# Gathering the first half of the token slots by row numbers, with blank slots zeroed on chip

### What does this kernel compute?

```python
xn = rms_norm(x, norm1_w)
q_m, k_m, v_m, o_m, i_m, f_m, q_a, k_a, v_a, g_m, g_a = split(xn @ w_in)
h_m = rms_norm(mlstm(silu(conv(q_m)), silu(conv(k_m)), v_m, i_m, f_m)) * sigmoid(o_m)
h_a = sliding_window_attention(q_a, k_a, v_a, sinks)   # chunks of 64, window 128
y = sigmoid(g_m) * (h_m @ w_proj_m) + sigmoid(g_a) * (h_a @ w_proj_a)
x = x + y @ w_out
x = x + peer(rms_norm(x, norm2_w))   # 8 heads x 16 experts: rows of expert_u and expert_v
```

### What was edited?

The load of the first half of `xs` by the SyncE queue is taken out. In its place VectorE sets that half to zero, and the GpSimd queue gathers rows of the same `x_seq` into it by row numbers. The numbers are made on chip: `slot_row` holds 256 + 2p + n for partition p and half n; a product of the `valid` row (1 for a slot with a token, 0 for a blank one) with a row of ones turns the flags to one per partition, and VectorE subtracts 256 where the flag is 1. The number is then the slot's row in `x_seq`, or 256 and above for a blank slot, which `bounds_check` skips. The second half is loaded as before, now as the first transfer of its queue. `x_seq` keeps its zero rows and its layout.

```diff
+        x_rows = x_seq.rearrange("p n d -> (p n) d")
+        slot_row, x_idx = stat[:, 13:15], mst[:, 0, 0:2].bitcast(U32)
...
         def _(sp):
-            for n in range(2):
-                sp.dma_start(xs[:, n, :], x_seq[:, n, :]).then_inc(x_in[n], 16)
+            sp.dma_start(xs[:, 1, :], x_seq[:, 1, :]).then_inc(x_in[1], 16)
...
             pool.memset(eps_t[:], EPS).then_inc(eps_set, 1)
+            pool.iota(slot_row, [[1, 2]], base=2 * P, channel_multiplier=2, allow_small_or_imprecise_dtypes=True).then_inc(slot_set, 1)
...
+            pool.wait_ge(x_rows_set, 1)
+            for n in (0,):
+                pool.wait_ge(x_blank, 1)
+                pool.indirect_dma_start(
+                    out=xs[:, n, :], out_offset=None, in_=x_rows,
+                    in_offset=bass.IndirectOffsetOnAxis(ap=x_idx[:, n:n + 1], axis=0),
+                    bounds_check=2 * P - 1, oob_is_err=False
+                ).then_inc(x_in[n], 16)
             pool.dma_start(wg[:], w_if).then_inc(wg_in, 16)
...
             pe.wait_ge(ones_set, 1)
+            for n in range(2):
+                mm = pe.matmul(PS[:, 1, 2 * n:2 * n + 2], valid[0:1, n * P:(n + 1) * P], ones[0:1, 0:2], start=True, stop=True)
+            mm.then_inc(valid_mm, 1)
...
+            dve.memset(xs[:, 0, :], 0.0).then_inc(x_blank, 1)
+            dve.wait_ge(slot_set, 1)
+            dve.wait_ge(valid_mm, 1)
+            dve.scalar_tensor_tensor(x_idx, PS[:, 1, 0:4].rearrange("p (n c) -> p n c", c=2)[:, :, 0], -2.0 * P, slot_row, ALU.mult, ALU.add
+                                     ).then_inc(x_rows_set, 1)
             dve.wait_ge(half_mm, 1)
```

More of the change, by code:

```diff
@@ L300, in block_program @@
         x_in = [sem(f"x_in{i}") for i in range(2)]
+        slot_set, valid_mm, x_blank, x_rows_set = sem("slot_set"), sem("valid_mm"), sem("x_blank"), sem("x_rows_set")
         masks_mm, masks_set, ones_set, half_mm, near_set = (
```

### What did one profiled run look like?

The page is one execution under the profiler, slowest core; times in us unless marked ns, Lnnn a source line. Parts: engine busy times, 40 slices in busy tenths (PEclk is TensorE's granted clock), DMA queues, the critical chain, the costliest instruction groups (busy, mean ns, idle before and its releaser), DMA issues.

```text
span 706.5 us, 8724 instructions; the slowest of 8 cores (698.0 to 706.5 us)
## 1 busy us (share of the span) xinstructions
PE 584.1 (83%) x2968; PEld 399.8 (57%) x2968; DVE 592.6 (84%) x893; ACT 451.4 (64%) x629; POOL 118.3 (17%) x98
## 2 busy tenths in 40 slices
PE   1699899999878989999797997989849789756185
PEld 1567688778656656679774554433426665336120
DVE  3999798898898999899868887889798989859950
ACT  2887977686857978989776876777746771013000
POOL 1000000010010000000010000001055477258740
PEclk9999999999989999999987998999969857789579
DMA  8999999999999999999999999999999999999996
GB/s 256 338 327 345 343 343 344 319 337 348 340 337 325 323 346 338 340 349 329 346 334 342 349 331 342 339 340 345 339 329 328 337 331 320 334 332 344 345 332 251
DMA packets 34219, 235.20 MB, mean 333 GB/s; under 512 B 5391, under 2 KB 5407, under 8 KB 5607
## 3 DMA queue, kind: packets, MB, share of 16 engines
q1 hardware_dynamic: 24048, 174.34, 72.9%
q0 software_dynamic: 9968, 60.25, 25.1%
q10 hardware_dynamic: 160, 0.07, 0.1%
HBM read 245.97 MB, written 0.26 MB: 349 GB/s over the span
## 4 chain that ended last, share of the span: by engine, by line
PE 35%; DVE 28%; DMA 22%; issue 7%; ACT 6%; another core or an unknown queue 1%; POOL 0%; POOLq 0%; DVEq 0%; SPq 0%; ACTq 0%
DMA raw<-in_units 14%; DVE wlo L1393 10%; PE PS L891 6%; PE PS L892 5%; DMA raw<-in_expert_u,eidx 3%; PE PS L901 3%; ACT whi L547 3%; PE PS L902 3%; DVE raw L1753 3%; DMA gx<-in_expert_v,vidx 3%; PE PS L946 3%; PE PS L886 2%; PE PS L888 2%; PE PS L887 2%; DVE gx L1753 2%
## 5 line engine op out<-in xcount | busy, mean ns | idle before, releaser
L1393 DVE TENSOR_TENSOR wlo<-raw,whi 128x1024 fp32r<-128x1024 f32 x328 | 389.1, 1231 | 38.1 <-ACT whi L547 20.2
L547 ACT ACTIVATE whi<-raw 128x1024 fp32r<-128x1024 f32 x328 | 333.7, 1054 | 102.0 <-DMA raw<-in_units 31.2
L891 PE MATMUL PS<-whi,xt 128*128 128x512 f32 x288 | 121.4, 422 | 11.9 <-DVE wlo L1393 11.9
L892 PE MATMUL PS<-wlo,xt 128*128 128x512 f32 x288 | 115.3, 400 | 0.0
L891 PEld LDWEIGHTS PS<-whi,xt 128*128 128x128 f32 x288 | 55.2, 192 | 32.3 <-DVE wlo L1393 13.8
L901 PE MATMUL PS<-whi,heads_t 128*64 128x512 f32 x128 | 58.0, 453 | 4.3 <-DVE wlo L1393 4.2
L892 PEld LDWEIGHTS PS<-wlo,xt 128*128 128x128 f32 x288 | 55.3, 192 | 9.1
L902 PE MATMUL PS<-wlo,heads_t 128*64 128x512 f32 x128 | 54.2, 424 | 0.0
L946 PEld LDWEIGHTS PS<-const,ev 128*128 128x128 f32 (+1 forms) x272 | 36.7, 204 | 23.2 <-ACT ev L642 12.5
L946 PE MATMUL PS<-const,ev 64*128 64x32 f32 (+2 forms) x272 | 38.4, 286 | 13.4 <-ACT ev L642 9.3
L464 POOL TENSOR_TENSOR kt<-kt,sig 128x1024 f32<-128x1024 f32 x2 | 6.4, 3180 | 192.3 <-ACT sig L624 192.3
(11 more groups left out here) (409 smaller groups left out, 906.8 us busy)
## 6 DMA issues: line engine op xcount, KB each, us to landing
raw<-in_units SPq DMA_DIRECT2D x164, 1024.0 KB, 12.2
xs<-in_x_seq SPq DMA_DIRECT2D x2, 1024.0 KB, 9.1
raw<-in_expert_u,eidx POOLq DMA_INDIRECT x17
x<-in_x_own POOLq DMA_DIRECT2D x1, 256.0 KB, 8.0
out<-ev SPq DMA_DIRECT2D x1, 256.0 KB, 2.0
raw<-in_expert_v,vidx POOLq DMA_INDIRECT x14
gx<-in_expert_u,eidx POOLq DMA_INDIRECT x9, 18.9
gx<-in_expert_v,vidx POOLq DMA_INDIRECT x9, 18.6
```

The source lines that it names most:

```text
L547: act.activation(whi[:, u % HI, :], raw[:, n % RAW, (u % 2) * HW:(u % 2 + 1) * HW], ACT.Copy).then_inc(hi_made, 1)
L891: pe.matmul(PS[:, b % 2, :], x, vh, start=first, stop=False)
L892: mm = pe.matmul(PS[:, b % 2, :], x, vl, start=False, stop=last)
L1393: dve.tensor_tensor(wlo[:, u % LO, :], raw[:, n % RAW, (u % 2) * HW:(u % 2 + 1) * HW], whi[:, u % HI, :].bitcast(F32), ALU.subtract).then_ ...
```

### How fast was the old version?

| what | value |
|---|---|
| time, median of 3 runs | 708.32 us (707.07 to 709.97) |
| profiled execution: its time | 708.66 us |
| profiled execution: span of the slowest core (core 0) | 706.5 us |
| spans of cores 0 to 7 | 706.5, 698.1, 701.3, 700.4, 700.9, 698.4, 703.2, 698.0 us |
| busy on core 0: PE, DVE, ACT, POOL | 584.1, 592.6, 451.4, 118.3 us |
| moved by core 0's unit queue, by its GpSimd queue | 174.34 MB, 60.25 MB |
| HBM read | 245.97 MB, 349 GB/s over the span |

### Did it help?

The edit cost 0.74% of the run time.

The changed kernel takes 713.08 us (median of 6 runs, 711.39 to 713.82) against 707.46 us of the kernel before in the same runs (706.25 to 709.97): ratio 1.0074, 95% interval 1.0059 to 1.009. It is slower by 0.7%. Its profiled execution took 713.8 us, with a span of 712.1 us on core 7.

What follows compares the result with a forecast made beforehand. The prediction took full DMA engines behind the start as the bound. Core 6, slowest at about 704.5 us, plus 2.2 us above its span made 706.6 us, 1.7 us less than 708.32; 8 chances in 10 between 703.0 and 711.0 us.

Steps and rivals of the forecast that it cites:

- What bounds the kernel: Behind the start the DMA engines are busy 0.97 to 1.00 of the time, at 324 to 337 GB/s.
- how a transfer shares the engines with the unit stream: Cores 6 and 7: gather beside the unit stream, about 6.3 + 2 x 3.1 + 1.5 = 14 us, root at 16.3 us.
- The blank cores: Cores 0 to 3: one megabyte not moved, worth 3.1 us; root 4 us earlier; core 0 from 706.5 to about 703.4 us.
- The start of the gather: Row numbers need head_const (2.93 us), a product and a VectorE step: start near 4.5 us, then descriptors about 1.8 us.
- What a late start costs: Cores 6 and 7: root 1 to 2 us late, carried on by the matmul chain; core 6 from 703.2 to about 704.5 us.
- The strongest other way: Gather takes 18.9 us like the tail's, holds cores 6 and 7 by 8 us: 713 us; slower by over 0.5%: chance 0.16.

### Why was the prediction wrong?

**What bounds the kernel.** The prediction had the DMA engines full behind the start, so that only a few us at the start are at stake. That was right: from 60 to 600 us the DMA share is 0.98 to 1.01 on every core of both kernels.

**The step that failed: how a transfer shares the engines with the unit stream.** The prediction let the gather alternate evenly by bytes with the units, 2 x 3.1 us for its megabyte and 1.5 us around it, landed at about 14 us on cores 6 and 7. It landed at 19.2 and 19.7 us, 13.6 and 13.4 us after its issue. With the unit stream held back the same gather took 6.1 us on core 6 and, with every row skipped, 2.3 us on core 0; beside the stream 13.6 and 9.7 us. So 7.4 to 7.5 us of waiting come on top on these two cores (5.9 to 8.5 us over all eight) whether the gather moves a megabyte or nothing, where even sharing would have added about 3 us to the full one and nearly nothing to the empty one. During the 13.4 us on core 7 the engines moved 300 GB/s, 4.0 MB; the gather's megabyte was a quarter of that, not half. A plain load of the same queue at the same place took 13.3 and 13.5 us on cores 6 and 7, so it is not the indirect form. In the DMA: Bandwidth & Descriptors page of the Trainium skill, section Queues, rings and completion order, each DMA engine takes turns between queues and drains a whole packet of several descriptors from one before it switches. The trace agrees only in direction: the gather's packets do get through before the stream pauses, and what is added does not follow the gather's own bytes. On core 0 it equals 7.4 / 3.1 = 2.4 units of the stream. The size of one turn was not measured, and whether the wait lies in the turns or in another part of the way from issue to completion stays open.

**The blank cores.** The prediction took half 0 of cores 0 to 3 as there from the memset on, let their root come 4 us earlier, and gave core 0 3.1 us for its megabyte. The bytes did go (235.20 to 234.17 MB), but the root waits for the gather's completion, 128 rows skipped or not: a skipped row is still a packet under 512 B (5391 to 5519). The root of core 0 came at 17.38 us instead of 15.16 us, and the megabyte saved ended as idle DMA time. So core 0, the slowest before and without which the time could not fall, got slower too: by 4.3 us in its median span.

**The start of the gather.** Forecast at 4.5 us, measured at 5.5 to 6.3 us on all cores. The small load that the row numbers need, `head_const`, was read on core 0 alone, where TensorE could use it at 2.93 us; over the cores that is 2.7 to 3.7 us before and 2.9 to 3.7 us after. On core 0 after, VectorE wrote the numbers at 4.59 us and the gather's instruction ran at 5.66 us:

```profile
4.59 0.16 DVE L1427 SCALAR_TENSOR_TENSOR mst<-PS,stat 128x2 uint32<-128x2 f32 x1 [1.50 <-PE PS L1133]
```

That instruction took 1.18 us, not the 1.8 us forecast for making the descriptors. These are small: with the wait for the numbers nearly taken away and the gather issued at 2.2 us, the square that follows its landing still started at 15.9 to 16.7 us.

**What a late start costs.** The prediction put 1 to 2 us of lateness on the end one for one. The lateness was mis-sized: even its own root at 16.3 us would have been 2.7 us late on core 7, whose root came at 13.62 us before. The rule roughly held: over the eight cores the root came 2.2 to 8.1 us later, 5.2 us in the mean, and the median spans grew by 3.1 to 7.7 us, 5.3 us in the mean. That lost DMA time carries the lateness to the end is read from the shares, 5.9 us lost in the mean; no run separates it from the chain of products behind the root. On core 0 the span grew by 4.3 us with the root only 2.2 us later. In its trace VectorE's low halves start 2.2 us later than before until 31 us and 4.4 us later from 38 us. TensorE had nothing to do from 7.3 to 18.9 us; its granted clock stood at 1.00 until 28 us and at 0.50, 1.2 GHz, from 30 to 36 us, where a matmul took 0.77 us instead of the 0.47 us of the same one at full clock:

```profile
25.51 0.47 PE L903 MATMUL PS<-whi,xt 128*128 128x512 f32 x1 [1.29 <-DVE wlo L1408]
...
30.29 0.77 PE L903 MATMUL PS<-whi,xt 128*128 128x512 f32 x1 [2.82 <-DVE wlo L1408]
```

The two stretches of core 0 after, with the granted clock in the third column from the right:

```profile
22.00:26.00 4.00, 2.71 (x15) 2.31 (x15) 3.28 (x7) 3.80 (x5) 0.00 (x0) 1.00 0.95 326
...
30.00:34.00 4.00, 3.71 (x13) 3.25 (x14) 2.77 (x7) 0.73 (x3) 0.00 (x0) 0.50 0.71 258
```

In the kernel before core 0 had 1.00 through the whole of 20 to 60 us, but cores 1, 4, 6 and 7 had such a dip between 26 and 32 us with no gather in the kernel. That the clock is the cause of these 2.2 us is read from the rows and was not isolated.

**The strongest other way.** The prediction's way to a slower time was a gather that takes as long as those of the tail, 18.9 us from issue to landing; it would land at 23 to 24 us on cores 6 and 7, hold their start by 8 us and give 713 us. It had the right kind of mechanism, a gather that lands far too late, but not the size: the gather took 13.4 to 13.6 us and landed by 19.7 us. That the time came out at 713.08 us is in part luck, since by the prediction's own 2.1 us for the square a landing at 23 to 24 us puts the root at 25 us or later, 10 us or more behind the kernel before, and not 8. It also was applied to cores 6 and 7 alone, while core 0 ended as late as they did (710.3 against 710.0 and 709.8 us).

**The main cause.** The first half of the slots arrives 8 to 13 us later than before (15.3 to 19.7 us against 6.4 to 7.8 us), because it moved from the head of the queue that feeds the kernel to a place beside it; these are the starts of its square, and the root behind it comes 2.2 to 8.1 us later. With the gather left out altogether and the first half merely loaded behind two units, its square at 17.8 to 19.6 us, the kernel lost as much: 713.9 and 715.4 us against 707.8 us. With all of the change but the gather, and the first half loaded second on the stream's own queue, it took 706.9 us.

### What carries over to other kernels?

A transfer that gates the start belongs at the head of the queue that fills the DMA engines; beside the full stream here even a gather that moved nothing took 7.4 us longer, the time of more than two of the stream's transfers. Rows that an indirect DMA skips save bytes, not packets nor the wait for completion, so count a gather's latency for the core where it moves nothing too. When a ring of buffers feeds a kernel that is short of DMA time for most of its length, as here, a first consumer that starts later than the ring can cover leaves idle DMA time that does not come back. Look for it as a hole in the DMA share behind the delay: here between 32 and 50 us, behind roots at 17.4 to 21.7 us.

### What did the runs show of the hardware?

- One GpSimd-queue gather of 128 rows, from issue to landing: 2.3 us with all rows skipped and 6.1 to 6.8 us with all 8 KB rows moved, with nothing but the end of one load beside it; 9.7 to 10.8 and 13.4 to 13.6 us beside a full SyncE queue.
- A megabyte of the GpSimd queue beside that stream took 12.4 to 13.5 us as a plain load and 13.4 to 14.5 us as a gather, whether it was issued at 2.2 or at 6.3 us.
- Each row skipped by the bounds check is one packet of under 512 B in the counts: 128 more on core 0, none more on core 7.
- On core 0 after, TensorE was idle from 7.3 to 18.9 us with the granted clock at 1.00; in the first 60 us the clock was at 0.50 only from 30 to 36 us. Before, cores 1, 4, 6 and 7 dipped to 0.50 to 0.57, in their lowest stretch of 2 us, between 26 and 32 us, and the other four did not.
